# Causal mask of the attention moved from TensorE to VectorE, with the values three units behind the scores

### What is the reference?

```python
SEQ, D_MODEL, MLA_HEADS = 2048, 1024, 8
MLA_NOPE, MLA_ROPE, MLA_VDIM, Q_BLOCK = 64, 32, 64, 128

def mla_attention(q, k, v):
    ...
    def block(args):
        i, qi = args
        s = jnp.einsum('bqhd,bkhd->bhqk', qi, k, preferred_element_type=jnp.float32) * scale
        qpos = i * Q_BLOCK + jnp.arange(Q_BLOCK)
        s = jnp.where(kpos[None, :] <= qpos[:, None], s, -jnp.inf)
        p = jax.nn.softmax(s, axis=-1)
        return jnp.einsum('bhqk,bkhd->bqhd', p.astype(v.dtype), v)
    ...

def reference(x, positions, g_in, w_in, ...):
    h = rmsnorm(x, g_in[l])
    proj = h @ w_in[l]
    ...
    q = (rmsnorm(c_q, g_q[l]) @ w_uq[l]).reshape(B, S, MLA_HEADS, MLA_QK)
    ...
    kv = (rmsnorm(c_kv, g_kv[l]) @ w_ukv[l]).reshape(B, S, MLA_HEADS, MLA_NOPE + MLA_VDIM)
    ...
    o_mla = mla_attention(q, k, v_mla).reshape(B, S, MLA_WIDTH)
    y_mla = (o_mla * jax.nn.silu(z_mla)) @ w_proj_mla[l]
    ...
    merged = jax.nn.sigmoid(gate_mla) * y_mla + jax.nn.sigmoid(gate_gla) * y_gla
    x = x + merged @ w_out[l]
    return rmsnorm(x, g_final)
```

### Which lines change?

The 128 mask matmuls go. After the exponential of a unit on the diagonal, VectorE takes the minimum of the probabilities and a tile that is 0 above the diagonal and 3e38 elsewhere, in place, 128 columns of both key tiles in one instruction (64 in all). `PTd` is the view that picks those columns: in the second tile they lie 128 further than in the first. The values follow the scores by three units instead of two, with four PT tiles instead of three (the fourth takes the place of a buffer of the front). The inverse of the sums stands in the same step as the last values of its block, where it stood one step behind them. The pieces of the projections are dealt to the units by a weight for each query chunk instead of nearly evenly.

```diff
--- before.py
+++ after.py
@@ -20,7 +20,8 @@
 C_CQ, C_CKV, C_KR, C_ZM, C_QG, C_KG, C_VG, C_ALR, C_ZG, C_GM, C_GG = (
     0, 384, 640, 672, 1184, 1696, 2208, 3232, 3248, 4272, 5296)
 NXB = 4
-NPT = 3
+NPT = 4
+LAG = 3
 UNITS = 40
 SCALE = 96.0 ** -0.5
 TWO_PI = 2 * math.pi
@@ -194,10 +195,11 @@
 
     def weight(u):
         p, c, hh, k = units[u]
-        return 0.6 + 0.6 if k == 2 * c + 1 else 1.0
+
+        return (1.2, 0.73, 0.57, 0.5)[c]
 
     ends = [v for v, (p, c, hh, k) in enumerate(units) if k == 2 * c + 1]
-    for u in range(len(units) + 5):
+    for u in range(len(units) + LAG + 2):
         if u < len(units):
             if u % UNITS == 0:
                 p = u // UNITS
@@ -217,12 +219,14 @@
                 fill, done, cost = [f for g in groups for f in group(g)], 0, 0.0
                 total = sum(weight(v) for v in range(u, u + UNITS))
             out.append(("S", u))
-        if u - 3 in ends:
-            out.append(("rcp", ends.index(u - 3)))
-        if 2 <= u < len(units) + 2:
-            out.append(("PV", u - 2))
-        if u - 4 in ends:
-            out.append(("scale", ends.index(u - 4)))
+        if 1 <= u < len(units) + 1 and units[u - 1][3] >= 2 * units[u - 1][1]:
+            out.append(("mask", u - 1))
+        if LAG <= u < len(units) + LAG:
+            out.append(("PV", u - LAG))
+        if u - LAG in ends:
+            out.append(("rcp", ends.index(u - LAG)))
+        if u - LAG - 1 in ends:
+            out.append(("scale", ends.index(u - LAG - 1)))
         if u < len(units):
             cost += weight(u)
             until = min(len(fill), int(math.ceil(len(fill) * cost / total)))
@@ -319,11 +323,12 @@
     slots = [A.tile(BF16, 4096) for _ in range(4)]
     off_oT = (A.top + 63) // 64 * 64
     oT = r3(A.tile(BF16, 4 * S), 4)
+    off_junk = (A.top + 63) // 64 * 64
     junk = A.tile(BF16, D)
     ident_b = A.tile(BF16, 128)
     ident_f = A.tile(F32, 128)
     ones_b = A.tile(BF16, 128)
-    maskb = A.tile(BF16, 128)
+    keepb = A.tile(BF16, 128)
     mask01 = A.tile(BF16, 128)
     eps_t = A.tile(F32, 1)
     half_t = A.tile(F32, 1)
@@ -355,7 +360,10 @@
     alr = at(o_Q, F32, S)[96:128, :]
     wga = at(o_Q + 8192, F32, 512)[96:128, :]
     V = [r3(at(o_V + 6144 * i, BF16, NT * 192), NT) for i in range(2)]
-    PT = [r3(at(o_PT + 2048 * i, BF16, 1024), 2) for i in range(NPT)]
+    off_PT = [base + o_PT + 2048 * i for i in range(NPT - 1)] + [off_junk]
+    PT = [r3(A.at(off_PT[i], BF16, 1024), 2) for i in range(NPT)]
+
+    PTd = [{n0: r3(A.at(off_PT[i] + 2 * n0, BF16, 1280), 2)[:, :, 0:128] for n0 in (0, 256)} for i in range(NPT)]
     rc = [at(o_rc + 2048 * i, F32, 512) for i in range(2)]
     Kall = r3(at(o_K, BF16, 4 * S), 4)
     cqT = r3(at(o_cq, BF16, 3 * S), 3)
@@ -428,6 +436,12 @@
     def block_ends(u):
         p, c, hh, k = UN[u]
         return k == 2 * c + 1
+
+    def on_diagonal(u):
+        p, c, hh, k = UN[u]
+        return k >= 2 * c
+
+    MASKS = [u for u in range(NU) if on_diagonal(u)]
 
     n_misc = 0
     for hf in range(2):
@@ -525,7 +539,7 @@
     d_q0 = [sem(f"d_q0_{c}") for c in range(NC4)]
     d_k1 = sem("d_k1")
     d_q = [None] + [sem(f"d_q{p}") for p in range(1, 4)]
-    p_pv, a_rln, a_rc = sem("p_pv"), sem("a_rln"), sem("a_rc")
+    p_pv, v_mask, a_rln, a_rc = sem("p_pv"), sem("v_mask"), sem("a_rln"), sem("a_rc")
     d_wga, d_gla = sem("d_wga"), sem("d_gla")
     a_gexp, a_gln, v_scan, a_dec, a_gB, a_gC = (
         sem("a_gexp"), sem("a_gln"), sem("v_scan"), sem("a_dec"), sem("a_gB"), sem("a_gC"))
@@ -882,15 +896,16 @@
                         e.wait_ge(d_k0[kt // 4], 32)
                     else:
                         e.wait_ge(d_k1, 32)
-                    mm = engine.matmul(bank(b + m)[:, n0:512], lhsT=Kall[0:96, i, kt * 128:(kt + 1) * 128], rhs=Qall[0:96, i, c * 512 + n0:(c + 1) * 512], start=True, stop=(j < 0))
-                    if j >= 0:
-                        mm = engine.matmul(bank(b + m)[:, n0:n0 + 128], lhsT=ident_b, rhs=maskb, start=False, stop=True)
+                    mm = engine.matmul(bank(b + m)[:, n0:512], lhsT=Kall[0:96, i, kt * 128:(kt + 1) * 128], rhs=Qall[0:96, i, c * 512 + n0:(c + 1) * 512], start=True, stop=True)
                 last_of(st, mm)
             elif st[0] == "PV":
                 u = st[1]
                 p, c, hh, k2 = UN[u]
                 n = block_of(u)
-                evacuated(("S", u))
+                if on_diagonal(u):
+                    e.wait_ge(v_mask, MASKS.index(u) + 1)
+                else:
+                    evacuated(("S", u))
                 e.wait_ge(g_vones, 1 if p % 2 == 0 else 2)
                 b = B.of["O", n][0]
                 if k2 == 0:
@@ -1093,7 +1108,11 @@
                 n0 = unit_n0(u)
                 b = filled(st)
                 if u >= NPT:
+
                     e.wait_ge(p_pv, u - NPT + 1)
+                elif u == NPT - 1:
+
+                    e.wait_ge(a_xss, NT)
                 elif u == 0:
 
                     for j in range(5):
@@ -1232,7 +1251,7 @@
         TS(out=ident_f, in0=iota_i, scalar1=0, scalar2=None, op0=ALU.is_equal).then_inc(v_const, 1)
         e.wait_ge(v_const, 1)
         CP(out=ident_b, in_=ident_f).then_inc(v_const, 1)
-        TS(out=maskb, in0=iota_i, scalar1=0, scalar2=-30000.0, op0=ALU.is_lt, op1=ALU.mult).then_inc(v_const, 1)
+        TS(out=keepb, in0=iota_i, scalar1=0, scalar2=3e38, op0=ALU.is_ge, op1=ALU.mult).then_inc(v_const, 1)
         TS(out=mask01, in0=iota_i, scalar1=0, scalar2=None, op0=ALU.is_ge).then_inc(v_const, 1)
 
 
@@ -1374,7 +1393,12 @@
                 piece_done(st[1])
 
         for st in ATTN:
-            if st[0] == "scale":
+            if st[0] == "mask":
+
+                u = st[1]
+                evacuated(("S", u))
+                TT(out=PTd[u % NPT][unit_n0(u)], in0=PTd[u % NPT][unit_n0(u)], in1=keepb.unsqueeze(1).to_broadcast([128, 2, 128]), op=ALU.min).then_inc(v_mask, 1)
+            elif st[0] == "scale":
                 n_o = st[1]
                 p, c, hh, k2 = UN[ENDS[n_o]]
                 vlo, slo = (0, 64) if hh == 0 else (64, 0)
```

### What does the profiler show before the change?

How to read it: one execution, slowest core, us unless ns; L and a number is a source line. 1 busy time by engine, 2 the same in 40 slices (tenths; PEclk the granted TensorE clock), 3 DMA queues, 4 the chain that set the end, 5 groups by cost and what they waited for, 6 DMA issues and landing times.

```text
span 763.3 us, 12032 instructions; the slowest of 8 cores (758.6 to 763.3 us)
## 1 busy us (share of the span) xinstructions
PE 715.3 (94%) x3704; PEld 343.6 (45%) x3704; DVE 385.4 (50%) x624; ACT 440.8 (58%) x784; POOL 60.7 (8%) x153
## 2 busy tenths in 40 slices
PE   4889988989989999999998999899999999999996
PEld 2534444444444444433334555344444444444442
DVE  5767654664355132366655988523222333233676
ACT  6587578788888798666665777532222111111544
POOL 4212010000000000000001333210000000000000
PEclk9999999999999999999999999999999999999999
DMA  6977081000000000600053554789210200000686
GB/s 157 235 195 119 8 131 21 1 15 1 1 15 1 1 1 0 104 8 0 1 90 63 78 79 86 112 175 196 47 41 3 52 1 1 0 1 1 210 311 252
DMA packets 37759, 53.71 MB, mean 70 GB/s; under 512 B 27569, under 2 KB 28081, under 8 KB 35650
## 3 DMA queue, kind: packets, MB, share of 16 engines
q1 hardware_dynamic: 34386, 33.48, 16.5%
q0 software_dynamic: 3312, 19.47, 15.2%
HBM read 56.28 MB, written 8.39 MB: 85 GB/s over the span
## 4 chain that ended last, share of the span: by engine, by line
PE 74%; issue 7%; ACT 7%; DMA 6%; DVE 5%; POOL 1%; SPq 0%; DVEq 0%; ACTq 0%; POOLq 0%
PE psum L989 14%; PE psum L915 7%; PE psum L999 7%; PE psum L984 7%; PE psum L931 7%; PE psum L885 6%; PE psum L903 5%; PE psum L818 5%; DMA arena<-x 4%; PE psum L978 4%; PE psum L922 2%; DMA arena<-arena 2%; ACT arena L1101 2%; PE psum L781 2%; PE psum L796 1%
## 5 line engine op out<-in xcount | busy, mean ns | idle before, releaser
L1101 ACT ACTIVATE arena<-psum 128x1024 bf16<-128x1024 f32 (+1 forms) x160 | 146.1, 935 | 30.3 <-PE psum L885 16.1
L1195 ACT ACTIVATE arena<-psum 128x512 f32<-128x512 f32 x64 | 38.2, 597 | 155.3 <-PE psum L989 155.3
L989 PE MATMUL psum<-arena 128*128 128x512 bf16 x512 | 120.9, 379 | 0.0
L885 PE MATMUL psum<-arena 96*128 96x512 bf16 (+1 forms) x320 | 89.1, 347 | 2.4 <-ACT arena L1101 2.0
L931 PE MATMUL psum<-arena 128*128 128x512 bf16 x384 | 89.8, 383 | 1.3 <-ACT arena L1157 1.3
L903 PE MATMUL psum<-arena 128*128 128x512 bf16 (+1 forms) x320 | 84.7, 346 | 5.5 <-DVE arena L1383 5.5
L989 PEld LDWEIGHTS psum<-arena 128*128 128x128 bf16 x512 | 50.0, 98 | 60.7 <-issue 0.5
L818 PE MATMUL psum<-arena 128*128 128x512 bf16 x256 | 74.0, 378 | 0.5 <-ACT arena L1020 0.2
L984 PE MATMUL psum<-arena 128*128 128x512 bf16 x256 | 60.5, 379 | 0.0
L915 PE MATMUL psum<-arena 128*128 128x512 bf16 x256 | 58.2, 380 | 0.4 <-DVE arena L1320 0.4
L1488 DVE SCALAR_TENSOR_TENSOR arena<-arena,psum 128x512 bf16<-128x512 f32 x32 | 22.0, 688 | 70.8 <-ACT arena L1195 70.8
(11 more groups left out here) (149 smaller groups left out, 1003.4 us busy)
## 6 DMA issues: line engine op xcount, KB each, us to landing
arena<-x SPq DMA_DIRECT2D x32, 512.0 KB, 6.0
arena<-w_blocks POOLq DMA_DIRECT2D x16, 1024.0 KB, 10.9
out<-arena SPq DMA_DIRECT2D x15, 512.0 KB, 3.8
arena<-w_cq POOLq DMA_DIRECT2D x3, 256.0 KB, 11.9
arena<-arena SPq DMA_DIRECT2D x12, 64.0 KB, 2.3
arena<-w_uq POOLq DMA_DIRECT2D x1, 576.0 KB, 8.0
arena<-w_ckv POOLq DMA_DIRECT2D x1, 512.0 KB, 18.1
arena<-w_ukv POOLq DMA_DIRECT2D x1, 512.0 KB, 12.9
```

The lines of the kernel that those rows point to most:

```text
L885: mm = engine.matmul(bank(b + m)[:, n0:512], lhsT=Kall[0:96, i, kt * 128:(kt + 1) * 128], rhs=Qall[0:96, i, c * 512 + n0:(c + 1) * 512], s ...
L989: mm = engine.matmul(bank(b), lhsT=wg[:, kc, cols], rhs=hT[:, kc, sl], start=(kc == 0), stop=(kc == 7))
L1101: engine.activation(out=PT[u % NPT][:, :, n0:512], in_=bank2(b)[:, :, n0:512], func=AF.Exp, scale=SCALE).then_inc(B.drained[b], 1)
L1195: engine.activation(out=yt[n % 2], in_=bank(b), func=AF.Tanh, scale=0.5).then_inc(B.drained[b], 1)
```

### How fast was the old version?

| | before |
|---|---|
| median of 3 runs | 765.4 us (765.14 to 767.53) |
| the profiled execution's own time | 764.86 us |
| span of its slowest core (core 7) | 763.3 us |
| TensorE (PE) matmul busy | 715.3 us, 94% |
| ScalarE (ACT) busy | 440.8 us, 58% |
| VectorE (DVE) busy | 385.4 us, 50% |
| chain that ended last: PE | 74% of the span |

### Did it help?

Change in run time: +0.18%.

The changed kernel took 767.85 us against 766.39 us for the kernel before (medians of 20 runs). The ratio is 1.0018, 95% interval 1.0010 to 1.0025: slower by a little under 0.2%.

The account below looks back on a forecast made before the run. TensorE was taken to set the attention stage, busy 207.45 of 219 us, with ScalarE close behind and VectorE with room. The terms summed to 7 + 6 - 0.5 = 12.5 us faster, so 753 us, range 747 to 760 us.

Parts of the forecast that it names:

- 7 us of matmul work: TensorE in attention: the 128 mask matmuls go, each costing about 0.055 us to the next start, about 7 us.
- 6 us of TensorE's idle time: Of TensorE's 11.5 us idle in attention, 6 us go: most of 5.5 us waiting for VectorE's scaling, some through new weights.
- 0.5 us given back: End of the attention stage: the longer lag of the values gives back perhaps 0.5 us.
- The price of the minima: VectorE in attention: 64 minima, bounded at 27 us by a 418 ns row, leave it free of about 206 us.
- The forecast's own way to a slower kernel: VectorE's order: copies queue behind minima awaiting exponentials, holding TensorE 13.4 us against 7 gained, 772 us; chance of slower 0.05.
- some of the rest: Short blocks, where ScalarE has two inversions for few units, get more pieces, taking some remaining TensorE idle; no separate size.

### Why was the prediction wrong?

The forecast was 753 us, 12.5 us faster, from three terms: 7 us of matmul work, 6 us of TensorE's idle time, and 0.5 us given back. Measured was 0.2% slower. The stretch from the first scores to the last values, on core 5, went from 218.7 to 221.0 us. What is called lost below is the part of it in which TensorE had no columns to work on, put down to the instruction that came late.

**The 7 us of work was right in size, and did lie on the engine that sets the stage.** By columns, work fell by 6.8 us, and the kernel before without its mask matmuls, and with nothing in their place, was faster by 0.6% (761.3 against 766.0 us), a stretch of 213.9 against 218.7 us. So 4.9 of the 6.8 us came through where nothing else changed.

**The price of the minima was the step that failed first.** The 64 minima by which VectorE now masks were counted as busy time of an engine with room: at most 27 us, which left VectorE free, so that in the sum they cost nothing. The room is there (108.6 us busy of 219), and a minimum takes only 286 ns. But VectorE now stands between the exponential and the values, and its list runs in order: a minimum waits behind copies and scalings, some of which themselves wait for TensorE or ScalarE. With the mask moved alone, in one place two minima whose exponentials had ended by 161.23 us began only at 162.13 us, behind a copy that had waited for earlier values, and TensorE stood for 1.31 us. Moving the mask to VectorE alone, with the lag and dealing of before, made the stretch 8.2 us longer than with no mask, all of it before the values, and the kernel 0.2% slower than before. This is the main cause: on TensorE the mask costs 4.9 us, on VectorE 8.2 us, or, with the third unit of lag that hides most of it, the price of that lag (below). The forecast's own way to a slower kernel (772 us) had the right queue but the other direction, copies held up behind minima. In the trace the minima stand behind the copies, and the loss before pieces, which wait for the copies, is the same with minima as with no mask (5.9 and 6.0 us at a lag of two).

**The 6 us of idle time were a gain that the lag turned into another wait.** The forecast said that with the values a unit later the 5.5 us of waiting for the scaling should mostly go. They went: the loss before values fell from 7.7 to 1.9 us. But with no mask and the old dealing, the third unit of lag by itself, for which the forecast gave back 0.5 us, made the stretch longer by 3.2 us on an undisturbed core: 7.2 us less before values, 8.8 us more before scores, 1.6 us more before pieces. Nearly all the wait for the scaling lay in the second-shortest chunk, where ScalarE is already busy 90% of the time in the kernel before; there the lag changed one wait for another and left 0.7 us. In the two longest chunks, where there was hardly any such wait to remove, it added 3.6 us before scores. TensorE, freed of one wait, runs two units on and stops at the next thing that comes late. Here that is an exponential behind the two inversions (changed kernel, core 5; L1120 is the exponential of the scores, L1135 and L1137 are the Ln and Exp that invert the sums, L899 are scores):

```profile
183.50 1.02 ACT L1120 ACTIVATE arena<-psum 128x1024 bf16<-128x1024 f32 x1
...
184.54 0.59 ACT L1135 ACTIVATE arena<-psum 64x512 f32<-64x512 f32 x1
...
185.23 0.63 ACT L1137 ACTIVATE arena<-arena 64x512 f32<-64x512 f32 x1
...
185.88 2.43 ACT L1120 ACTIVATE arena<-psum 128x1024 bf16<-128x1024 f32 x3
...
187.05 0.33 PE L899 MATMUL psum<-arena 96*128 96x256 bf16 x2 [0.72 <-ACT arena L1120]
```

ScalarE has no pause over 0.1 us from 183.50 to 188.31 us, and scores can go only two units ahead of it, so of the inversions' 1.34 us (184.54 to 185.88) 0.72 us comes out as TensorE standing. In head pairs 1 to 3 such a gap, of 0.23 to 0.73 us, recurs in every block of the two long chunks, always at its sixth unit. Why a lag of three makes it longer was read, not tested: at a lag of three the values of a block's last, shortened unit fall just after the scores that precede the inversion, so TensorE has less work in the window in which ScalarE has more.

**The two costs do not add, which is why undoing one part recovered nothing.** With the new dealing the stretch is 215.5 us with no mask and a lag of two, 220.9 with the mask matmuls, 220.9 with minima at a lag of two, and 221.0 with minima at a lag of three: at either lag the mask costs on VectorE at least what it cost on TensorE (on cores whose clock stayed up: 214.5, 219.8, 220.9 and 220.9). The minima cost 5.4 us at a lag of two (215.5 to 220.9) and 1.2 us at a lag of three (219.8 to 221.0; 2.9 us with the old weights, on a core whose clock stayed up); the lag costs 4.3 us without minima (215.5 to 219.8) and 0.1 us with them. The third unit does hide the minima, for about the price that they have unhidden. In the changed kernel with the lag set back to two the time was equal to before (ratio 1.0002), with the old weights 1.0035, and without minima 1.0015.

**The new weights were expected to take some of the rest, and did not.** On the kernel before they alone cost 2.2 us of stretch, 1.1 us on the one core whose clock stayed up. They put more pieces on the two shortest chunks, where the loss before pieces rose from 0.7 to 6.3 us; over the whole stage that loss rose (5.7 to 9.1 us) more than the loss before values fell (7.7 to 4.8). At a lag of three, with minima, they took about 0.5 us off the last three head pairs; whether they help in all there is not sure.

What stays open is how much of the lag's cost is the place of the short values, and how much the copies at the start of a head pair, which wait a unit longer; giving those starts other pieces first moved that wait into the next chunk, for a gain of about 1 us that the intervals do not make sure and that five of eight cores do not show in the stretch. No run put the minima ahead of the copies in VectorE's list either, so that their place in that list costs the 8.2 us is read from the traces, not tested by changing it.

### What carries over to other kernels?

Price work that moves to an engine with room by the place it takes in the chain, not by its busy time: ask what stands ahead of it in that engine's list, and whether that in turn waits for the engine which you mean to relieve. A wait removed from an engine that is fed by a second, nearly full one (here 183 of 219 us) is a gain only if the next thing to come late has slack; over the whole change, 5.5 us of waiting for the scaling came back as 5.8 us more of waiting for exponentials. A longer lag buys one wait off with another, so try it alone before it is bundled.

### What did the runs show of the hardware?

A short idle of TensorE cost clock on top, on some cores. With no mask and a lag of three, scores on core 1 waited 1.81 us for a transfer, until 116.32 us. The same window on core 1 and then on core 5, where that wait was 0.5 us (the granted clock is the third number from the end):

```profile
116.00:120.00 4.00, 3.68 (x12) 1.56 (x13) 0.06 (x1) 1.82 (x3) 0.00 (x0) 0.62 0.00 0
```

```profile
116.00:120.00 4.00, 4.00 (x22) 1.81 (x21) 1.29 (x2) 3.50 (x6) 0.00 (x0) 1.00 0.02 4
```

The granted clock fell from the level of 2.4 GHz to that of 1.2 GHz after the idle (0.62 is the mean of the 4 us), and the matmuls' starts lay 0.43 us apart instead of 0.21. A second fall on core 1 followed an idle of 1.98 us that ended at 133.79 us, in a wait for a copy of ScalarE. The length of the idle alone does not decide it: on core 5 the same matmul stood for the same 1.98 us, until 130.29 us, and the clock stayed up. First core 1, then core 5:

```profile
132.00:138.00 6.00, 4.21 (x20) 2.22 (x21) 1.97 (x3) 4.85 (x7) 0.23 (x1) 0.72 0.28 48
```

```profile
120.00:132.00 12.00, 10.02 (x58) 4.90 (x57) 6.63 (x10) 9.97 (x13) 0.23 (x1) 1.00 0.14 27
132.00:138.00 6.00, 6.00 (x32) 2.67 (x30) 2.23 (x4) 4.44 (x7) 0.00 (x0) 1.00 0.05 10
```

After this idle the clock fell on cores 1, 2 and 3 and stayed at 1.00 on the other five; what separates them is not shown. The stretch of core 1 was 221.7 us, that of core 5 217.1 us, so part of what this run lost in time (ratio 0.9999) is clock, and the time of the slowest core overstates what the lag costs by itself.
